# First block's mixers: convolved groups dealt out between query, key and value groups, with some steps moved

## The edit

The units, their sizes and all that is computed stay. In `stage_a` the order of groups changes: after index groups and the first convolved group, ten times a convolved group and one of query, key or value by turns (and the order of the convolved ones: 8, 10, 0, 1, 2, 3, 9, 11, 4 to 7). Convolved groups so end at units 6, 8, 12, 16, 20, 24, 28, 32, 36, 40, 44, 48, before at 6, 8, 10, 12, 18, 20, 22, 24, 38, 40, 42, 44. Apart from the first they all fall to bank 0. In `A_TICKS` (now written without `one_sooner`) `ssd`'s third to last steps of its first group and all of its second group come two positions later (18 to 28 become 20 to 30, 28 to 38 become 30 to 40), and four steps of `attn0` one or two later (38, 40, 42, 44, 46 become 40, 41, 43, 45, 47). All other steps stand at the positions they had. ScalarE's list has 92 changes of function table, before 88.

```diff
     xc = [split_group("xc", l, o, w, 8, [[(5704 + 128 * (2 * o + j), 128)] for j in range(2)], "h")
-          for o in (8, 10, 0, 1, 9, 11, 2, 3, 4, 5, 6, 7)]
+          for o in (8, 10, 0, 1, 2, 3, 9, 11, 4, 5, 6, 7)]
...
-    return (iq + ik + xc[:4] + [q[0], k[0]] + xc[4:8] + [q[1], k[1]] + v + xc[8:] + [q[2], k[2], q[3], k[3]]
+    between = [q[0], k[0], q[1], k[1]] + v + [q[2], k[2], q[3]]
+    return (iq + ik + xc[:1] + [g for pair in zip(xc[1:], between) for g in pair] + [k[3]]
             + ga + gm + z + ao + so + out)
...
-A_TICKS = one_sooner({
...
+A_TICKS = {
...
-    "ssd": [9, 11, 13] + [17, 19, 21, 23, 25, 27] + [29, 31, 33, 35, 37, 39] + [45, 47, 49, 51, 53, 55]
+    "ssd": [8, 10, 12] + [16, 20, 22, 24, 26, 28] + [30, 32, 34, 36, 38, 40] + [44, 46, 48, 50, 52, 54]
```

More of the change, by code:

```diff
@@ L316, in one_sooner @@
     return {k: [t - (t >= dict(later).get(k, first)) for t in v] for k, v in ticks.items()}
-A_TICKS = one_sooner({
[L320 to L324, removed]
-    "ssd": [9, 11, 13] + [17, 19, 21, 23, 25, 27] + [29, 31, 33, 35, 37, 39] + [45, 47, 49, 51, 53, 55]
[L326 to L329, removed]
+A_TICKS = {
+    "dt": [6, 7],
+    "attn0": [5, 6, 8, 10, 12, 14, 16, 18, 20, 22, 24, 26, 28, 30, 32, 34, 40, 41, 43, 45, 47, 50, 52, 54, 56, 58, 60,
+              62, 64, 66, 68, 70],
+    "attn1": [5, 6, 8, 10, 12, 14, 17, 19, 21, 23, 30, 32, 34, 36, 38, 40, 42, 44, 46, 48, 50, 54, 56, 58, 60, 62, 64,
+              66, 68, 70, 72, 74],
+    "ssd": [8, 10, 12] + [16, 20, 22, 24, 26, 28] + [30, 32, 34, 36, 38, 40] + [44, 46, 48, 50, 52, 54]
+           + [56, 58, 60, 62, 64, 66] + [68],
+    "gate0": [75, 77, 79], "gate1": [79, 81, 83], "gate2": [83, 85, 87], "gate3": [87, 89, 91],
+    "cuto": [80, 82],
+}
 C_TICKS = one_sooner({
```

## The program it belongs to

```python
h = rms_norm(x, norm1_g[l]) * (1.0 + sc1) + sh1
proj = h @ w_in[l]
q, k, v, iq, ik, iw, z, xbc, dt_raw, ga, gm = jnp.split(proj, SPLIT_POINTS, axis=-1)
q = apply_rope(rms_norm(q...), cos, sin); k = apply_rope(rms_norm(k...), cos, sin)
o_attn = dsa_attention(q, k, v, iq, ik, iw, n_keep) @ w_attn_o[l]   # top 64 of 256 keys by iq.ik
xbc = jax.nn.silu(causal_dwconv(xbc, ssm_conv_w[l], ssm_conv_b[l]))   # 4 taps
xs, bm, cm = jnp.split(xbc, [D_INNER, D_INNER + SSM_GROUPS * D_STATE], axis=-1)
y = ssd_scan(xs * dt_g, a_dt, bm, cm)   # cb = cm.bm, times exp(segsum), times xs
o_ssm = (gated norm of y) @ w_ssm_o[l]
mixed = (sigmoid(ga) * o_attn + sigmoid(gm) * o_ssm) @ w_out[l]
x = x + g1 * mixed
```

## Baseline

| | |
|---|---|
| median of three runs | 2216.67 us |
| the profiled execution | 2218.72 us, span 2216.9 us |
| busy in the span | TensorE 96%, VectorE 76%, ScalarE 62% |
| stage A of layer 1, first to last matmul of a unit | 47.0 to 461.9 us |
| stage A of layer 2 | 661.7 to 1074.8 us |
| chain that ended last | TensorE 82%, VectorE 9%, ScalarE 5% |

### Profiler output for the unedited kernel

The page is one execution under the profiler, slowest core; times in us unless marked ns, Lnnn a source line. Parts: engine busy times, 40 slices in busy tenths (PEclk is TensorE's granted clock), DMA queues, the critical chain, the costliest instruction groups (busy, mean ns, idle before and its releaser), DMA issues.

```text
span 2216.9 us, 42170 instructions
## 1 busy us (share of the span) xinstructions
PE 2134.7 (96%) x17320; PEld 2049.7 (92%) x17320; DVE 1677.3 (76%) x3036; ACT 1368.2 (62%) x2173; POOL 123.2 (6%) x148
## 2 busy tenths in 40 slices
PE   2999999999999999999999999999999998999999
PEld 2988899999999888999999999899999997999999
DVE  6888878679968987786789976667788774667654
ACT  3678877456646788674675455864554666755542
POOL 0000000000000000000003011000030110000000
PEclk9999999999999999999999999999999999999999
DMA  7545667657764455566565541445666522555664
GB/s 286 159 142 184 201 202 246 204 187 267 261 215 153 125 188 175 190 230 198 161 195 180 184 124 59 139 157 181 194 185 188 161 89 93 157 169 170 190 190 124
DMA packets 110016, 393.67 MB, mean 178 GB/s; under 512 B 12256, under 2 KB 13568, under 8 KB 109696
## 3 DMA queue, kind: packets, MB, share of 16 engines
q1 hardware_dynamic: 96192, 342.52, 48.7%
q0 software_dynamic: 11904, 43.03, 5.8%
q10 hardware_dynamic: 1728, 5.43, 0.6%
HBM read 389.88 MB, written 1.05 MB: 176 GB/s over the span
## 4 chain that ended last, share of the span: by engine, by line
PE 82%; DVE 9%; ACT 5%; issue 2%; DMA 1%; SPq 0%; DVEq 0%; ACTq 0%
PE bank L567 81%; DVE WL L1662 2%; ACT WH L1108 2%; ACT scr L1108 1%; DMA ring<-in_w 1%; DVE arena L1758 1%; ACT arena L1108 1%; PE bank L653 1%; ACT L1097 1%; DVE scr L1741 1%; DVE scr L1956 1%; DVE small L1955 0%; DVE scr L1758 0%; DVE scr L1943 0%; DVE scr L2333 0%
## 5 line engine op out<-in xcount | busy, mean ns | idle before, releaser
L1108 ACT ACTIVATE WH<-ring 128x1024 fp32r<-128x1024 f32 (+1 forms) x634 | 666.4, 1054 | 687.0 <-PE bank L567 664.1
L567 PE MATMUL bank<-HTH,WH 128*128 128x256 f32 x3376 | 964.9, 286 | 16.8 <-ACT arena L1108 8.2
L567 PE MATMUL bank<-HTL,WH 128*128 128x256 f32 x3376 | 951.5, 282 | 0.0
L567 PE MATMUL bank<-HTH,WL 128*128 128x256 f32 x3376 | 951.0, 282 | 0.0
L1662 DVE TENSOR_TENSOR WL<-ring,WH 128x1024 fp32r<-128x1024 f32 (+1 forms) x628 | 767.1, 1228 | 184.5 <-ACT WH L1108 181.7
L567 PEld LDWEIGHTS bank<-HTH,WH 128*128 128x128 f32 x3376 | 639.3, 189 | 28.1 <-issue 13.8
L567 PEld LDWEIGHTS bank<-HTL,WH 128*128 128x128 f32 x3376 | 639.2, 189 | 1.5 <-issue 1.0
L567 PEld LDWEIGHTS bank<-HTH,WL 128*128 128x128 f32 x3376 | 639.1, 189 | 0.0
L567 PE MATMUL bank<-ff2h,WH 128*128 128x256 f32 x512 | 143.8, 281 | 0.0
L567 PE MATMUL bank<-ff2l,WH 128*128 128x256 f32 x512 | 143.8, 281 | 0.0
L567 PE MATMUL bank<-ff2h,WL 128*128 128x256 f32 x512 | 143.8, 281 | 0.0
(11 more groups left out here) (333 smaller groups left out, 3426.4 us busy)
## 6 DMA issues: line engine op xcount, KB each, us to landing
ring<-in_w SPq DMA_DIRECT2D x616, 512.0 KB, 4.1
arena<-in_wada POOLq DMA_DIRECT2D x80, 512.0 KB, 4.8
ring<-in_w SPq DMA_DIRECT2D x24, 384.0 KB, 3.1
arena<-in_wada SPq DMA_DIRECT2D x8, 512.0 KB, 18.2
arena<-in_wada ACTq DMA_DIRECT2D x8, 512.0 KB, 20.1
XT<-in_xt SPq DMA_DIRECT2D x1, 1024.0 KB, 9.1
arena<-in_s POOLq DMA_DIRECT2D x4, 256.0 KB, 3.1
ring<-in_w SPq DMA_DIRECT2D x8, 128.0 KB, 2.0
```

What stands on the lines that cost most here:

```text
L567: ins = e.matmul(out, a, b, start=(start and i == 0), stop=(stop and i == len(pairs) - 1))
L1108: return e.activation(out, a, func, **kw)
```

## A guess before measuring

TensorE, busy 96% of the span, was taken as the bound; 0.8 + 0.85 + 2.4 + 1.75 = 5.8 us of added waits gave 2222.4 us beside the median of 2216.67. Own range 2219.5 to 2225, wide range 2210 to 2229.

## Measured

The kernel needs nearly the same time, 0.42% more.

The changed kernel takes 2226.80 us, median of five runs (2225.69 to 2228.66), beside 2216.79 for the kernel before on the same chip (five runs, 2216.41 to 2220.81): 1.0042 times as long, 95% interval 1.0027 to 1.0056. (The ratios in this document are taken over all runs of both kernels, so they differ a little from those of the medians.) That is slower, on the side the forecast took for the likelier one. It is inside the wide range of 2210 to 2229, but above the forecast's own range of 2219.5 to 2225, and 4.4 us over the predicted time.

A forecast was written before the change was run, and what follows sets the result against it.

The forecast's parts named there:

- VectorE's list at A: Mixers, TensorE's waits on the first state products: product done at 130.6, wait 5.05 us; +0.8 and +0.85 us by layer.
- the bracket on unit 23: Aside: part of the first state product's wait stands ahead of unit 23, whose bank 0 is read out at 124.7.
- the sign that was named: Sign of being right: waits on the state product form one stretch of 4.5 to 5.5 us between units 23 and 24.
- B: Mixers, attn1's scores waiting for VectorE's rotation: a 2.9 us wait in layer 1; +2.4 and +1.75 us by layer.
- The clock at nothing: Behind the state-product wait: the same slow stretch, costing 3.2 us, follows again; term 0, bounds -3.2 us a layer and 0.
- the rival that was given 15%: Behind the rotation wait: it brings its own slow stretch, 2 x 3.2 us more, 2228.8 us; 15%.
- its smaller case: The slow stretch behind the rotation wait comes in one layer only, 2225.6 us.
- the clock holds: Behind the state-product waits: waits move but the clock stays full in both layers, 5.8 - 6.4, 2216 us; 18%.
- The rest at nothing: Other convolved groups, four more table changes, four moved attn0 steps: no cost; table changes, unhidden, 0 to 5.2 us.
- VectorE did not catch up: Rival: state product there by 125.5, its waits and slow stretches go, -14.9 us, 2206 or 2201 us; 16%.
- B is covered: Rival: state-product waits unchanged and no added wait on the rotation, 2217 to 2218.5 us; 12%.
- ScalarE as the bound: Rival: ScalarE's table changes push hi and the softmax, up to 5.2 us more, 2227.6 us; 4%.

The follow-up runs named there:

- Run 12: The change with the convolved group that ends at unit 32 exchanged with the value group ahead of it; 2220.42 us, 1.0016 of the kernel before.
- run 1: The kernel before's group order with the change's step positions (A_TICKS); 2217.53 us, 0.9994 of the kernel before.
- run 4: The change with attn1's later top-64 rounds at positions 23, 25, 27 instead of 19, 21, 23; 2217.57 us, 1.0000 of the kernel before.
- run 2: The change with attn0's four steps at 41, 43, 45, 47 put at 42, 44, 46, 48; 2225.17 us, 1.0028 of the kernel before.
- run 9: Run 12 with attn1's later top-64 rounds at positions 23, 24, 27; 2211.19 us, 0.9965 of the kernel before.
- run 8: The kernel before with attn1's later top-64 rounds at 25, 27, 28 instead of 19, 21, 23; 2224.37 us, 1.0026 of the kernel before.
- run 11: Run 1 with attn1's later top-64 rounds at positions 23, 24, 27; 2214.26 us, 0.9986 of the kernel before.
- run 7: Run 1 with attn1's later top-64 rounds at positions 25, 27, 28; 2223.44 us, 1.0026 of the kernel before.
- 3: The change with the third value group put ahead of a convolved group, which then ends at unit 34 instead of 32; 2225.33 us, 1.0028 of the kernel before.
- 5: The change with attn1's first scores at 37 instead of 36 and its later top-64 rounds at 23, 24, 27; 2226.22 us, 1.0035 of the kernel before.
- 6: The change with attn1's first scores at position 37 instead of 36; 2235.49 us, 1.0079 of the kernel before.
- 10: Run 9 with attn0's last top-64 rounds at 23 instead of 22 and four attn0 steps at 42 to 48; 2210.84 us, 0.9961 of the kernel before.

## Review

### Why the prediction was right, and where it was off

**VectorE's list at A: right.** Read-out at 106.75 (forecast 106.7), product done at 130.57 (130.6). The sum of rows held to 0.1 us over 24 us, since the list has no gap in it. TensorE came half a microsecond later than put, so the term is +0.36 and +0.44 instead of +0.8 and +0.85. The wait is split as the bracket on unit 23 said, but most of the first part is at the spreading of position 22, which waits for the transpose; so the sign that was named, one stretch of 4.5 to 5.5 us on the state product, did not come as such (2.76 us are on the product).

**B: right.** Layer 1 runs 1.58 us ahead of before at unit 31 (161.59 for 163.17). With that added, the softmax comes at 171.07 (forecast 171.14), the rotation ends at 185.41 (185.5) and TensorE comes at 182.76 (182.6). The waits are 2.79 and 1.68 us; with the 0.40 us that fell away the terms are +2.4 and +1.7, as forecast. Run 12 shows the cause: without the read-out in front they are 0.49 and 0.

**The clock at nothing: this step failed, by its size and in both directions.** At A the slow stretch halved in both layers, some -1.5 and -1.4 us, about half of the -3.2 that was the term's lower bound. In layer 1 a new stretch followed B, +1.7: the rival that was given 15%, in one layer only, as its smaller case said. And in the later stages, which the change doesn't touch, after has 24.3 us of slow stretches within its span where before had 17.8, 6.6 more, worth up to half of that; the span there grew by 1.9. No term of the sum stood for these. That the misses in the mixers partly cancel (-1.5, -1.4 and +1.7 us) is luck, and all of this is one execution of each kernel. Which wait is followed by a slow stretch can't be read from its length (2.76 us with and without in run 1, 2.79 with and 2.81 without in the change and run 4), and so neither the forecast's "should again be followed" nor the rival "the clock holds" could have been settled from the trace of before.

**The rest at nothing: nearly.** 0.3 to 0.4 us a layer for the odd positions (run 2) was missing. Waits 4.9, clock in the mixers -1.2, odd positions 0.7: 4.4 of the 4.75 us measured there; 0.35 us stays unexplained.

**From one execution to a median.** The forecast was laid from before's profiled execution to its median by taking off 2.05 us. After's profiled run fell 1.11 under its own median instead. So of the miss of 4.4 us, 1.2 is in the traces (6.97 for 5.8: the mixers 1.05 us less than forecast, the rest later and in the clock), and 3.2 (2.05 + 1.11) in where the two profiled executions lie among their runs.

**Rivals.** VectorE did not catch up (no product by 125.5). The clock did not hold at A, in either layer. "B is covered" fell. ScalarE as the bound fell: run 9 makes as many table changes as the change and is faster than before, which makes 88. The table rows of the change and of run 9:

```profile
L1098 ACT ACT_TABLE_LOAD x92 | 118.0, 1283 | 21.6 <-DMA arena<-in_crow 13.1 <-PE bank L568 4.8 <-DVE scr L1759 2.2
```
```profile
L1101 ACT ACT_TABLE_LOAD x92 | 118.0, 1283 | 21.8 <-DMA arena<-in_crow 13.0 <-PE bank L571 5.1 <-DVE scr L1762 2.2
```

The Trainium skill ("ScalarE: Activation LUTs", section "What ACT_TABLE_LOAD costs") puts a drain of 1380 ns beside the load; by an estimate from it B's softmax would have been 2.8 us later than 171.14, and the trace has it at 169.49, which is 171.07 with the 1.58 us added: the row decides, there is no such price here.

### What to carry to other kernels

Where an engine that isn't the bottleneck works off a list in a fixed order, an operation's lateness is the sum of the list since its last gap, and that sum can be made from rows of the old trace, also for an order that hasn't run; here it came out to a tenth of a microsecond at A and at B. It holds as long as nothing in the list waits for another engine: the 3.25 us that VectorE idled for ScalarE in run 8 are in no such sum. To win, move work out of such a run of the list into a gap of that engine, found as an idle time in its own timeline: in the dealt-out order the rounds brought 9 us three or four positions later, near a gap (run 4). What a place is worth hangs on the rest of the list: in the order of before it brought 1 to 3 us (run 11 beside run 1), and five or six positions later, past the gap, the rounds cost 6 us (run 7 beside run 1, run 8 beside before). Look also at what stands next behind the moved piece, in the list and among those who ask, since a wait that goes at one step tends to come back at the next (runs 3, 5, 6, 10).

### What the runs showed of the hardware

The granted clock is 0.50 (1.2 GHz of the two levels) in stretches of 3.41 or 6.83 us that follow some of TensorE's waits and not others of the same length, even in the same program: behind 2.76 us in layer 1 of run 1 but not behind 2.76 in layer 2. Between programs it is the same: behind 2.79 in the change but not behind 2.81 in run 4. In runs 9 and 10, with no wait over 0.81 us between units 12 and 53, none stands there, nor in run 11 with waits of up to 1.43. The clock goes with the time of a run beyond what was edited: run 1's runs go from 2212.65 to 2220.53, with the mean granted clock of the core at 0.997 in the fastest and 0.992 in the slowest. What decides it wasn't tried.
